# A hybrid decoder step: projection 6's high products before the B and C products, the sum of squares one projection later

## What was changed

TensorE's `proj` is split in `proj_high` and `proj_low`. The high products of projection 6 are issued before the B and C products, the low ones where the whole projection stood. The product that sums the squares stands after projection 2 of the next group (for the last group directly behind it), and ScalarE's copy of its result stands after it has emptied projection 2. TensorE's group 0 is written out ahead of the loop.

```diff
@@ ScalarE, group(g, first, last)
                 silu(0)
                 evac(g, 2)
+                if not first:
+                    act.wait_ge(CB_ready.sem, CB_ready.at(g, 0))
+                    ch.tell(act_f(rsg, bCB[:, 0:T], ACT.Copy), CB_free, 0)
                 silu(1)
...
                 if not last:
                     evac(g, 11)
-                    act.wait_ge(CB_ready.sem, CB_ready.at(g, 2))
-                    ch.tell(act_f(rsg, bCB[:, 0:T], ACT.Copy), CB_free, 1)
@@ TensorE
-            def proj(g, i):
+            def proj_high(g, i):
...
                     mm(bP[i % 2][:, 0:T], hi, h_lo[:, k, :], start=False, stop=False)
+            def proj_low(g, i):
                 pe.wait_ge(w_small.sem, w_small.at(g, i + 1))
...
+            def proj(g, i):
+                proj_high(g, i)
+                proj_low(g, i)
...
-            def group(g, last):
+            def squares(g):
+                pe.wait_ge(sq_ready.sem, sq_ready.at(g, 0))
+                for j in range(2):
+                    ins = mm(bCB[:, 0:T], ones, tw[:, j, 0:T], start=(j == 0), stop=(j == 1))
+                ins.then_inc(CB_ready.sem, 1)
+
+            def group(g, first, last):
...
-                for i in range(2, 6):
+                proj(g, 2)
+                if not first:
+                    squares(g)
+                for i in range(3, 6):
                     proj(g, i)
 
+                proj_high(g, 6)
                 pe.wait_ge(silu_done.sem, silu_done.at(g, 4))
                 pe.wait_ge(CB_free.sem, CB_free.at(g, 0))
...
                 cum_rows(0)
-                proj(g, 6)
+                proj_low(g, 6)
...
-                pe.wait_ge(sq_ready.sem, sq_ready.at(g, 1))
-                for j in range(2):
-                    ins = mm(bCB[:, 0:T], ones, tw[:, j, 0:T], start=(j == 0), stop=(j == 1))
-                ins.then_inc(CB_ready.sem, 1)
-
-            with pe.Fori(0, G - 1) as g:
-                group(g, False)
-            group(G - 1, True)
+            group(0, True, False)
+            with pe.Fori(1, G - 1) as g:
+                group(g, False, False)
+            group(G - 1, False, True)
+            squares(G)
```

## What the kernel has to compute

```python
h = rmsnorm(x, lw['g_mix'])
proj = h @ lw['w_in']
...
xbc_c = jax.nn.silu(xbc_c).astype(jnp.float32)
...
cb = jnp.einsum('bcqgn,bcsgn->bcgqs', Cc, Bc)
y_diag = jnp.einsum('bcgqs,bcghqs,bcsghp->bcqghp', cb, decay, x)
...
y_b = y_ssd.reshape(bsz, L, D_INNER) * jax.nn.silu(z.astype(jnp.float32))
y_b = grouped_rmsnorm(y_b, lw['ssd_norm_g'], SSD_GROUPS).astype(x.dtype)
```

## The kernel as it stood

| | |
|---|---|
| time, median of 3 runs | 911.96 us (908.06 to 912.42) |
| the profiled execution, its own time | 914.82 us |
| its span in the profile | 912.7 us |
| TensorE (PE) busy | 854.4 us, 94% |
| VectorE (DVE) busy | 550.4 us, 60% |
| ScalarE (ACT) busy | 459.3 us, 50% |
| share of PE in the chain that ended last | 73% |
| mean granted TensorE clock | 0.961 |

### Profiler output for the unedited kernel

How to read it: one execution, slowest core, us unless ns; L and a number is a source line. 1 busy time by engine, 2 the same in 40 slices (tenths; PEclk the granted TensorE clock), 3 DMA queues, 4 the chain that set the end, 5 groups by cost and what they waited for, 6 DMA issues and landing times.

```text
span 912.7 us, 16502 instructions
## 1 busy us (share of the span) xinstructions
PE 854.4 (94%) x5331; PEld 649.3 (71%) x5331; DVE 550.4 (60%) x1052; ACT 459.3 (50%) x785; POOL 166.5 (18%) x214
## 2 busy tenths in 40 slices
PE   6579999999999999999979999999999999999996
PEld 3468988898898888899869997774444344443474
DVE  2676778778787877878786552374333252343465
ACT  2466687777768677877893331174111111111163
POOL 0033335242443525153310000002000000000000
PEclk9969899999989999999979999989999999999998
DMA  8137273835628283554719513985999999999801
GB/s 222 47 78 189 74 213 87 215 93 134 189 69 231 79 216 95 157 153 107 222 56 284 174 47 93 332 306 205 396 391 397 392 395 394 393 396 392 301 1 52
DMA packets 208602, 188.53 MB, mean 207 GB/s; under 512 B 8000, under 2 KB 166392, under 8 KB 208568
## 3 DMA queue, kind: packets, MB, share of 16 engines
q1 hardware_dynamic: 206116, 186.53, 63.9%
q10 hardware_dynamic: 2452, 1.57, 0.7%
HBM read 176.88 MB, written 11.21 MB: 206 GB/s over the span
## 4 chain that ended last, share of the span: by engine, by line
PE 73%; DVE 9%; ACT 8%; issue 6%; DMA 1%; DVEq 1%; ACTq 0%; SPq 0%
PE bank L1844 13%; PE bank L1877 6%; PE bank L1525 6%; PE bank L1526 5%; PE bank L1529 5%; PE bank L1801 5%; PE bank L1897 3%; PE bank L1731 3%; PE bank L1795 3%; PE bank L1707 3%; PE bank L1600 3%; PE bank L1696 2%; PE bank L1702 2%; PE bank L1594 2%; ACT cv L759 1%
## 5 line engine op out<-in xcount | busy, mean ns | idle before, releaser
L1525 PE MATMUL bank<-h_hi,whi 128*128 128x288 f32 x640 | 187.3, 316 | 3.7 <-DVE h_lo L1046 2.1
L1526 PE MATMUL bank<-h_lo,whi 128*128 128x288 f32 x640 | 181.6, 306 | 0.0
L1417 DVE TENSOR_TENSOR xT<-xT,bank 128x288 f32<-128x288 f32 x128 | 51.0, 450 | 140.3 <-PE bank L1801 140.1
L1525 PEld LDWEIGHTS bank<-h_hi,whi 128*128 128x128 f32 x640 | 127.0, 199 | 10.8 <-issue 6.8
L1526 PEld LDWEIGHTS bank<-h_lo,whi 128*128 128x128 f32 x640 | 127.0, 198 | 0.9
L1053 DVE TENSOR_TENSOR wlo<-wb,whi 128x1024 fp32r<-128x1024 f32 x82 | 107.1, 1308 | 27.4 <-ACT whi L728 20.0
L728 ACT ACTIVATE whi<-wb 128x1024 fp32r<-128x1024 f32 x82 | 86.9, 1061 | 28.4 <-PE bank L1529 15.1
L1529 PE MATMUL bank<-h_hi,wlo 128*128 128x288 f32 x640 | 98.8, 297 | 0.0
L1529 PEld LDWEIGHTS bank<-h_hi,wlo 128*128 128x128 f32 x640 | 90.8, 191 | 0.1
L978 ACT ACTIVATE Gs<-bank 128x512 f32<-128x512 f32 x16 | 9.6, 597 | 131.4 <-PE bank L1844 131.4
L1877 PE MATMUL bank<-wb,a_T 128*64 128x512 f32 x256 | 58.5, 598 | 0.0
(11 more groups left out here) (392 smaller groups left out, 1616.4 us busy)
## 6 DMA issues: line engine op xcount, KB each, us to landing
wb<-in_w SPq DMA_DIRECT2D x80, 1024.0 KB, 13.8
wb<-in_w_in SPq DMA_DIRECT2D x80, 512.0 KB, 4.1
wb3a<-in_w SPq DMA_DIRECT2D x16, 1024.0 KB, 13.7
arena<-in_state_ssd SPq DMA_DIRECT2D x16, 512.0 KB, 6.1
out_new_ssd_s<-arena SPq DMA_DIRECT2D x16, 512.0 KB, 6.0
wb<-in_w_br_ssd SPq DMA_DIRECT2D x16, 512.0 KB, 6.0
wb<-in_w_br_lru SPq DMA_DIRECT2D x8, 512.0 KB, 5.6
wb<-in_w_out SPq DMA_DIRECT2D x8, 512.0 KB, 4.3
```

The lines of the kernel that those rows point to most:

```text
L1417: v.tensor_tensor(xT[:, p + 4 * h, :], xT[:, p + 4 * h, :], BACK[2 * (p % 2) + h][:, 0:T], ALU.add).then_inc(cmb_done.sem, 1)
L1525: mm(bP[i % 2][:, 0:T], hi, h_hi[:, k, :], start=(k == 0), stop=False)
L1526: mm(bP[i % 2][:, 0:T], hi, h_lo[:, k, :], start=False, stop=False)
```

## A guess before measuring

The prediction took TensorE, busy almost without a hole, as the bound: holes of 8.2 + 2.6 = 10.8 us, less about 1.3, gain 9.5 us, giving 902.5 us, between 897 and 908; faster by over 0.5%: 0.80.

## On the chip

The edit saved 0.68% of the run time.

Over 13 executions each the kernel took 903.23 us (901.78 to 905.47) after the change and 908.64 us (904.64 to 914.46) before it: ratio 0.9932, 95% interval 0.9911 to 0.9952, that is 4.4 to 8.1 us gained. The 911.96 us that the forecast started from was a median of three. The profiled execution after took 902.88 us, close to its median; the one before took 914.82 us, 6 us above its own, so the two traces differ by more than the kernels do.

What follows compares the result with a forecast made beforehand.

Steps and rivals of the forecast that it cites:

- That the holes would vanish: TensorE's waits before the B and C products (8.2 us, seven groups) and for ScalarE's square (2.6 us, three groups) would go.
- That the later B and C products would do no harm: B and C products and first transposes come 1.4 us later; VectorE takes these only at 282.34, about that much slack.
- The sum, 8.2 + 2.6 = 10.8 us less about 1.3 us: TensorE's waits for the SiLU of C and the squares added up, less about 1.3: gain 9.5 us.
- The 2.6 us for the squares: TensorE's wait for ScalarE's square before the squares' product, three groups, counted as gain; the last group's wait stays.
- The 1.3 us for the neighbours: Taken off the 10.8 us sum for what TensorE's neighbours cannot follow.
- The clock: A changed pattern of TensorE's clock could move the forecast by some us either way.
- The rival, slower by 11 us: Later transposes delay VectorE; decays-to-y path closes groups; 1.4 us lost in each of eight, 923 us; slower by over 0.5%: 0.05.

## Looking back

### Why the prediction was nearly right in the time and too high in the gain

**Main cause.** The gain of 5.4 us (908.64 to 903.23 us, ratio 0.9932, 0.9911 to 0.9952) comes from projection 6's high products running in the hole in which TensorE waited for the SiLU of C. With these products moved alone the kernel took 902.94 us, ratio 0.9939 to the kernel before: the whole gain. Projection 6 then ends earlier, and ScalarE, which needs its result before it takes the next weights, waits 0.17 us at that place instead of 0.58; an undisturbed group takes 51.26 us instead of 51.67, the same 0.41 us. With the same hole filled by repeated products, so that projection 6 ended no earlier, the wait stayed at 0.58 us, the group at 51.68 us and the kernel at 909.91 us, ratio 0.9999. Seven periods shorter by 0.41 us would make about 3 of the 5.4 us, and the fastest executions before and after lie as far apart (904.64 and 901.78 us). The rest is not shown; the likely cause is TensorE's clock, below.

**That the holes would vanish** was right. The 8.2 us wait of the B and C products and the 2.6 us of square waits inside the loop are not in the trace after.

**That the later B and C products would do no harm** was right. Their transposes were done at about 275.4 us in the group looked at, and VectorE reached them at 276.95 us, behind its own queue.

**The sum, 8.2 + 2.6 = 10.8 us less about 1.3 us, was the step that failed.** It took TensorE's idle time for time on the path. TensorE was 94% busy and 73% of the chain, but a second path was as long: a loop of ScalarE and VectorE, in which TensorE stood with projection 6. After the change this loop alone closes each group; the chain of one holds no TensorE, where before it held about 31 of 51.7 us. An undisturbed group went from 51.67 to 51.26 us, 0.41 us, while the hole removed from it was up to 1.6 us. Part of the difference came back as 3.5 us of new waits of TensorE for VectorE. Cutting 0.93 us of TensorE work out of every group bears it out: nothing gained in the changed kernel (902.61 us against 903.23), about 3 us in the kernel before (ratio 0.9967), and in both an undisturbed group as long as without the cut (51.28 and 51.66 us).

**The 2.6 us for the squares were worth nothing.** With only the squares' product and copy moved the kernel took 908.78 us against 909.72, ratio 0.9989 (0.9967 to 1.0012). TensorE passed the squares sooner and then waited longer for ScalarE and VectorE, 8.9 us instead of 8.2 for the SiLU of C and 1.2 us for weights; the period of an undisturbed group stayed at 51.7 us. A hole ahead of another whose end is set elsewhere adds nothing.

**The 1.3 us for the neighbours** named the right effect and was too small: of 10.8 us, about 5 were kept.

**Why 902.5 us still met 903.23.** The forecast gained 9.5 us from a median of three of 911.96 us; thirteen executions of the kernel before have their median at 908.64 us. The start was 3.3 us too high and the gain 4.1 us too large, and the two nearly cancel: that the time came so close is luck.

**The clock.** The forecast allowed some us for it either way. In the trace before, the granted clock fell to 1.2 GHz right behind a 1.6 us hole in two groups, which then took 53.2 and 53.1 us instead of 51.7. Another group had the half clock for twice as long at its start and took 52.5 us. After, it falls once at the end of every group, where the chain runs on VectorE, and the periods stay at 51.25 us. Between the two traces this is worth some 3 to 4 us, but the trace before is of an execution 6 us above its median. By the medians it may be the 2 to 2.5 us that the steady groups leave open. Filling the hole with repeated products took away the falls behind it and moved no median (909.91 us against 910.26), but it does not rule this out: these products are 1.6 us of work, they held the B and C products up by 0.9 to 1.5 us in three groups, and the fastest such execution was 2.7 us slower than the fastest before. How the gain divides between the earlier end of projection 6 and the clock stays open.

**The rival, slower by 11 us,** did not come: it needed the path from the transposes through the decays to wait for the later products, and VectorE was behind them already. Its other half, that not TensorE's own work closes each group, was right. The first and the last group do not follow the rule of 0.41 us: the first period went from 52.30 to 50.49 us, with half as much half clock in it, the last from 49.18 to 49.14.

### What to carry to other kernels

Before idle time of the busiest engine is added up, measure the period of the loop on an instruction that runs once in it, and look for the neighbour's instruction that waits for that engine: what the neighbour waits beyond its usual delay (here 0.58 - 0.17 = 0.41 us) bounds the gain of an undisturbed pass, the engine's own hole (here 1.6 us) does not. A hole ahead of another whose end is set elsewhere is worth nothing by itself. To learn which engine closes a loop, cut a known amount of its work and see whether the period follows, and not only the time. Products that are added to fill a hole are work too: see whether the chain runs through them before their effect is read as that of the hole.

### What the runs showed of the hardware

Two VectorE instructions with two SBUF inputs were held up while GpSimd ran a two-input product: the scan took 0.76 us alone and 2.43 us when it met GpSimd's 2.10 us product, ending 0.6 us after it, and an addition took 0.49 us alone and 1.15 us in part under it. VectorE's additions with a PSUM input in the same place kept their 0.69 us. The Trainium skill says of this, in "GPSIMD Engine Reference", section 1, Specifications, that GpSimd's SBUF interfaces are shared with VectorE, with contention for "DVE instructions in a 2-port perf mode or with two SBUF inputs"; the trace agrees. Reordering a VectorE queue can cost by this alone: 1.1 us in each of five groups here.

In the loop TensorE's granted clock fell from 2.4 to 1.2 GHz although no wait of TensorE there was longer than 1.6 us, and before the change it did so behind holes of 1.60 and 1.56 us and not behind others of 1.51 and 1.54 us. The Trainium skill, "TensorE: Matmul & The Clock Gate", Part 1, puts it that "the default state is throttled, and activity releases the throttle"; in agreement with that, the kernel before had falls in the middle of a group only behind this hole, and none was left there when it was filled, by useful or by repeated products.
